# Stick-breaking head by head, and the latents' up-projections ahead of its output projection, in a two-block transformer kernel

**Profiler page.** One profiled execution on the slowest core, in us unless ns is written; L12 is line 12 of the kernel. 1 busy time (PEld: TensorE's weight loads), 2 busy tenths in 40 slices (PEclk: granted clock), 3 DMA queues, 4 the chain that ended last, 5 costly groups with the idle time before them and its releaser, 6 DMA issues.

```text
span 2729.0 us, 33054 instructions
## 1 busy us (share of the span) xinstructions
PE 2592.2 (95%) x12109; PEld 2142.2 (78%) x12109; DVE 1691.5 (62%) x2227; ACT 1180.0 (43%) x1506; POOL 149.2 (5%) x211
## 2 busy tenths in 40 slices
PE   3999996959989999999999999999999999999998
PEld 3878885747878888888888888878878888888886
DVE  6888987788867764545445565457654545454444
ACT  2543434334454444444334544534454444444443
POOL 1211110111101100000000000000000000000000
PEclk9999998989999999999999999999999999999999
DMA  8988892846958866666655656531366666665554
GB/s 303 332 282 273 298 313 98 293 144 223 322 159 281 278 206 192 185 192 200 192 193 190 190 162 183 179 117 47 120 189 186 191 187 190 189 188 185 194 194 158
DMA packets 269003, 559.41 MB, mean 205 GB/s; under 512 B 22784, under 2 KB 24528, under 8 KB 268240
## 3 DMA queue, kind: packets, MB, share of 16 engines
q1 hardware_dynamic: 235216, 453.57, 53.2%
q0 software_dynamic: 26752, 96.48, 10.7%
q10 hardware_dynamic: 6912, 7.73, 0.8%
HBM read 555.60 MB, written 2.11 MB: 204 GB/s over the span
## 4 chain that ended last, share of the span: by engine, by line
PE 91%; DVE 5%; issue 1%; DMA 1%; ACT 1%; SPq 0%; DVEq 0%; ACTq 0%
PE ps L462 55%; PE ps L467 28%; DMA ada_raw<-in_w_ada 1%; PE ps L498 1%; DVE acc L338 1%; PE ps L2311 1%; PE ps L1398 1%; PE ps L354 1%; PE ps L2167 1%; DVE acc_odd L338 1%; DVE w_lo L431 0%; PE ps L2340 0%; PE ps L276 0%; PE ps L2322 0%; ACT w_hi L402 0%
## 5 line engine op out<-in xcount | busy, mean ns | idle before, releaser
L431 DVE TENSOR_TENSOR w_lo<-raw,w_hi 128x1024 fp32r<-128x1024 f32 x846 | 1033.6, 1223 | 848.4 <-PE ps L467 773.1
L402 ACT ACTIVATE w_hi<-raw 128x1024 fp32r<-128x1024 f32 x846 | 893.5, 1062 | 1165.6 <-PE ps L467 439.7
L462 PE MATMUL ps<-w_hi,xt_hi 128*128 128x512 f32 x2496 | 987.8, 396 | 14.8 <-ACT w_hi L402 10.6
L462 PE MATMUL ps<-w_hi,xt_lo 128*128 128x512 f32 x2496 | 976.0, 391 | 0.0
L467 PE MATMUL ps<-w_lo,xt_hi 128*128 128x512 f32 x2496 | 669.3, 390 | 0.3 <-DVE w_lo L431 0.3
L462 PEld LDWEIGHTS ps<-w_hi,xt_hi 128*128 128x128 f32 x2496 | 470.8, 189 | 115.7 <-issue 11.2
L467 PEld LDWEIGHTS ps<-w_lo,xt_hi 128*128 128x128 f32 x2496 | 469.5, 188 | 100.2 <-DVE w_lo L431 1.4
L462 PEld LDWEIGHTS ps<-w_hi,xt_lo 128*128 128x128 f32 x2496 | 471.2, 189 | 94.7
L462 PE MATMUL ps<-w_hi,ht_hi 128*128 128x512 f32 x704 | 274.7, 390 | 0.0
L462 PE MATMUL ps<-w_hi,ht_lo 128*128 128x512 f32 x704 | 274.0, 389 | 0.0
L467 PE MATMUL ps<-w_lo,ht_hi 128*128 128x512 f32 x704 | 188.2, 389 | 0.0
(11 more groups left out here) (359 smaller groups left out, 1582.4 us busy)
## 6 DMA issues: line engine op xcount, KB each, us to landing
raw<-in_w_in SPq DMA_DIRECT2D x208, 512.0 KB, 4.6
raw<-in_w_ffn_in SPq DMA_DIRECT2D x176, 512.0 KB, 3.8
ada_raw<-in_w_ada POOLq DMA_DIRECT2D x128, 512.0 KB, 5.6
raw<-in_w_ffn_out SPq DMA_DIRECT2D x88, 512.0 KB, 4.6
raw<-in_w_gate SPq DMA_DIRECT2D x88, 512.0 KB, 3.7
raw<-in_w_up SPq DMA_DIRECT2D x88, 512.0 KB, 4.4
raw<-in_w_down SPq DMA_DIRECT2D x88, 512.0 KB, 4.3
raw<-in_w_out SPq DMA_DIRECT2D x64, 512.0 KB, 4.4
```

What stands on the lines that cost most here:

```text
L402: act.activation(w_hi[:, w % HI, :, :], raw[:, w % RAW, :, :], ACT.Copy).then_inc(hi_ready, 1)
L431: dve.tensor_tensor(w_lo[:, w % LO, :, :], raw[:, w % RAW, :, :], w_hi[:, w % HI, :, :].bitcast(F32), ALU.subtract).then_inc(raw_used, 1)
L462: pe.matmul(bank[t][:, :], g.lhs(part, g.k0 + 2 * s + k, t), w_hi[:, w % HI, k, :], start=(s == 0 and k == 0 and part == 0), stop=False)
```

**Timings so far.**

- median of three runs: 2732.0 us (2729.41 to 2737.89)
- the profiled execution: 2730.92 us, its span 2729.0 us
- busy, share of the span: PE 95%, DVE 62%, ACT 43%, POOL 5%
- DMA: 559.41 MB, 205 GB/s on average
- `w_proj_sb`, `w_uq`, `w_ukv`: from 477.5 to 569.35 us
- MLA's output projection starts: 632.82 us

**Computes.**

```python
h = _rms(x, g_norm1) * (1 + sc1) + sh1
proj = h @ w_in
c_q, c_kv, k_pe, q_sb, k_sb, v_sb, gl_a, gl_b = jnp.split(proj, ...)   # 512, 512, 64, 3 x 1024, 2 x 2048
q = (_rms(c_q, g_q_latent) @ w_uq).reshape(B, S, 8, 192)
kv = (_rms(c_kv, g_kv_latent) @ w_ukv).reshape(B, S, 8, 128 + 128)
k_nope, v = kv[..., :128], kv[..., 128:]
k = jnp.concatenate([k_nope, k_pe_h], axis=-1)                         # one k_pe for all heads
q = _rms(q, g_q_head);  k = _rms(k, g_k_head)
q, k = (concatenate([a[..., :128], _rope(a[..., 128:], pos)]) for a in (q, k))
y_a = causal softmax attention of q, k, v, scale 192 ** -0.5           # "MLA"
z = q_sb @ k_sb * 128 ** -0.5                                          # stick-breaking, 8 heads
log_beta = log_sigmoid(z)
log_one_minus = where(mask, log_sigmoid(-z), 0)
tail = reversed exclusive cumsum of log_one_minus over the keys
y_b = where(mask, exp(log_beta + tail), 0) @ v_sb
merged = sigmoid(gl_a) * (y_a @ w_proj_mla) + sigmoid(gl_b) * (y_b @ w_proj_sb)
x = x + gt1 * (merged @ w_out)
```

**Patch.** Stick-breaking: each head has a bank of its own for z and for the tail (`ps[h]`), so PE waits for no copy. Absolute value, exp and log run on ACT head by head, in place in `mz`; the tail sums now include the key itself, with negated matrices (`neg_upto`, `neg_ones`), so that one DVE instruction per head before them and one behind them do. The sigmoids of the gates (`gates_piece`) leave this stretch, as does the latents' norm, which stands ahead of it. Of eight `ada` slots, three lie behind the copies, three between the arguments (`SB_SLOTS`), and none behind.

The order of the products becomes `w_uq`, `w_ukv`, `w_proj_sb`, for SP's loads too. Beside them run the pieces that `heads_...` did: beside `w_uq` the sines, the sigmoids in four quarters, the shared key's squares and its rotation; beside `w_ukv` q's squares by head with ACT's own sum, and q's rotation in four steps; beside `w_proj_sb` k's squares, the sums, the roots, the scaling of k, and the twelve turns, of which ACT takes the first four. q is no longer multiplied by its norm: the attention's Exp has it in its scale, and the negated maximum in the factor it is multiplied with. In MLA the pipeline is one head deeper, with four score banks and four probability buffers. The `stations` change with it.

```diff
-            pe.wait_ge(turn_scaled, turn_sb.at + 2 * (h // 2) + 2)
-            if h - 3 > 0:
-                pe.wait_ge(z_copied, h - 3)
-            b = ps_gemm[h % 4]
+            pe.wait_ge(turn_scaled, turn_sb.at + (2 * (h // 2) + 2 if h < 5 else 8))
+            b = ps[h]
...
+            pe.wait_ge(m_ready, h + 1)
+            b = ps[h]
+            pe.matmul(b[:, 0:SEQ], neg_upto[:, :], soft(h)[:, 0:SEQ], start=True, stop=False)
+            pe.matmul(b[:, P:SEQ], neg_ones[:, :], soft(h)[:, SEQ:BL], start=False, stop=True)
+            pe.matmul(b[:, SEQ:BL], neg_upto[:, :], soft(h)[:, SEQ:BL], start=True, stop=True).then_inc(tail_filled, 1)
...
+        dve.memset(neg_ones[:, :], -1.0).then_inc(neg_ready, 1)
+        dve.scalar_tensor_tensor(neg_upto[:, :], const[:, C_AFTER:C_AFTER + P], -1.0, ident, ALU.mult,
+                                 ALU.subtract).then_inc(neg_ready, 1)
...
+            dve.tensor_copy(zs[:, h, :], ps[h][:, 0:BL]).then_inc(z_copied, 1)
+        ada.multiply(dve, 3)
...
+            dve.wait_ge(z_log, h + 1)
+            dve.wait_ge(z_copied, h + 1)
+            dve.scalar_tensor_tensor(soft(h), zs[:, h, :], 0.0, soft(h), ALU.max, ALU.add).then_inc(m_ready, 1)
+        for h in range(H):
...
+            dve.tensor_tensor(zs[:, h, :], zs[:, h, :], ps[h][:, 0:BL], ALU.add).then_inc(arg_ready, 1)
+            if h in SB_SLOTS:
+                ada.multiply(dve, SB_SLOTS[h])
...
+        act.wait_ge(turn_scaled, turn_sb.end)
+        for h in range(H):
+            act.wait_ge(z_copied, h + 1)
+            act.activation(soft(h), zs[:, h, :], ACT.Abs).then_inc(z_abs, 1)
+            act.wait_ge(z_abs, h + 1)
+            act.activation(soft(h), soft(h), ACT.Exp, scale=-1.0).then_inc(z_exp, 1)
+        for h in range(H):
+            act.wait_ge(z_exp, h + 1)
+            act.activation(soft(h), soft(h), ACT.Ln, bias=ones[:, 0:1]).then_inc(z_log, 1)
...
+    def gates_piece(act, i):
+        if i == 0:
+            act.wait_ge(evac_done, g_in2.c + 1)
+        c0, c1 = ((GB0, NIN), (GA0, GB0))[i // 2]
+        act.activation(proj[:, i % 2, c0:c1], proj[:, i % 2, c0:c1], ACT.Sigmoid).then_inc(gates_ready, 1)
...
+    SB_SLOTS = {0: 1, 2: 1, 4: 1}
...
+    g_uq.needs, g_ukv.needs = turn_lat[0].ready, turn_lat[1].ready
...
+        if u == 0 and j is None:
+            nc.vector.wait_ge(gates_ready, 4)
+            nc.vector.wait_ge(evac_done, g_ukv.c + g_ukv.n)
...
+    def head_square(act, i):
...
+        h, t = divmod(i % 16, T)
+        src, w = (q4[:, t, h, :], HQ) if i < 16 else (k4[:, t, h, :], P)
...
+        act.wait_ge(sq_ready, T + i - 1)
+        act.activation(sq_junk[:, i % 2, 0:w], src, ACT.Square,
+                       accum_out=hstat[:, i // 16, 8 * t + h:8 * t + h + 1]).then_inc(sq_ready, 1)
...
+        dve.tensor_scalar(hstat[:, 2, :], hstat[:, 4, :], mla_scale, None, ALU.mult).then_inc(hn, 1)
+        dve.tensor_scalar(hstat[:, 3, :], hstat[:, 4, :], -mla_scale, None, ALU.mult).then_inc(hn, 1)
...
+    def keys_scaled(dve, t):
+        dve.tensor_tensor(k4[:, t], k4[:, t], hs(5)[:, t, :, None].broadcast_to([P, 8, P]), ALU.mult
+                          ).then_inc(heads_ready, 1)
...
+    def rope_keys_scaled(dve):
+        dve.wait_ge(roped_k, 7)
+        dve.tensor_tensor(rope_k[:, :, :, :], rope_k1[:, :, None, :].broadcast_to([P, T, 8, ROPE]),
+                          hs(5)[:, :, :, None].broadcast_to([P, T, 8, ROPE]), ALU.mult).then_inc(heads_ready, 1)
...
+    def rope_queries(dve, step):
...
+        if step == 0:
+            dve.wait_ge(evac_done, g_uq.c + g_uq.n)
+            dve.tensor_tensor(rope_q[:, :, :, :], q4[:, :, :, P:HQ],
+                              brd[:, 0:64][:, None, None, :].broadcast_to([P, T, 8, ROPE]), ALU.mult).then_inc(roped_q, 1)
...
-    turn_qk = Plain([qk_unit(q_dst, qn_src, u, colb[:, 60:61]) for u in range(4)]
-                    + [qk_unit(k_dst, kn_src, u, colb[:, 61:62]) for u in range(4)]
-                    + [qk_unit(q_dst, pe_src(0), u, None) for u in (4, 5)]
-                    + [qk_unit(k_dst, pe_src(8), u, None) for u in (4, 5)])
...
+    pe_src = lambda src: (lambda t, m: src(t)[:, P * (m - 8):P * (m - 7)])
+    by_act = lambda act, dst, bank: act.activation(dst, bank[:, :], ACT.Copy, scale=colb[:, 60:61])
+    by_dve = lambda dve, dst, bank: dve.tensor_scalar(dst, bank[:, :], colb[:, 61:62], None, ALU.mult)
...
+    turn_qk = Units([qk_unit(q_dst, qn_src, u, by_act) for u in range(4)]
+                    + [qk_unit(q_dst, pe_src(lambda t: proj[:, t, 0:512]), u, plain) for u in (4, 5)]
+                    + [qk_unit(k_dst, kn_src, u, by_dve) for u in range(4)]
+                    + [qk_unit(k_dst, pe_src(lambda t: proj[:, t, 512:1024]), u, plain) for u in (4, 5)])
...
-                if 2 * (h - 2) > 0:
-                    pe.wait_ge(p_exp, 2 * (h - 2))
-                b, r = ps_gemm[h % 3], slice(64 * (h % 2), 64 * (h % 2) + 64)
+                if h == 2:
+                    pe.wait_ge(evac_done, g_psb.c + 4)
+                if h >= 4:
+                    pe.wait_ge(p_exp, 2 * (h - 3))
+                b, r = s_bank(h), slice(64 * (h % 2), 64 * (h % 2) + 64)
...
-            if 2 <= i < H + 2:
-                h = i - 2
+            if 3 <= i < H + 3:
+                h = i - 3
...
+                dve.wait_ge(hn, 5)
                 dve.wait_ge(s_max, 3 * h + 2)
-                dve.tensor_scalar(mst[:, 1, 2 * h:2 * h + 2], mst[:, 0, 2 * h:2 * h + 2], -mla_scale, None,
+                dve.tensor_tensor(mst[:, 1, 2 * h:2 * h + 2], mst[:, 0, 2 * h:2 * h + 2], hs(3)[:, :, h],
...
+            if i in MLA_SLOTS:
+                ada.multiply(dve, 1)
...
-                    act.activation(pbuf[:, h % 3, lo:up], ps_gemm[h % 3][:, lo:up], ACT.Exp,
-                                   bias=mst[:, 1, 2 * h + t:2 * h + t + 1], scale=mla_scale,
+                    act.activation(pbuf[:, h % 4, lo:up], s_bank(h)[:, lo:up], ACT.Exp,
+                                   bias=mst[:, 1, 2 * h + t:2 * h + t + 1], scale=hs(2)[:, t, h:h + 1],
...
-    stations += [(None, 0, 0, 8)]
-    stations += [(g_psb, u, s, 1 if s < 3 else 0) for u in range(4) for s in range(4)]
-    stations += [(g_uq, u, s, 1 if u < 2 else 0) for u in range(3) for s in range(2)]
-    stations += [(g_ukv, u, s, 1 if u < 3 else 0) for u in range(4) for s in range(2)]
-    stations += [(None, 0, 1, 10)]
-    stations += [(g_pmla, u, s, 1 if s > 1 else 0) for u in range(4) for s in range(4)]
-    stations += [(g_out, u, s, 1 if s < (6, 5, 5, 0)[u] else 0) for u in range(4) for s in range(8)]
+    stations += [(None, 0, 0, 6)]
+    stations += [(g_uq, u, s, 1) for u in range(3) for s in range(2)]
+    stations += [(g_ukv, u, s, 1 if u in (0, 3) else 0) for u in range(4) for s in range(2)]
+    stations += [(g_psb, u, s, 1 if 4 * u + s in (0, 1, 2, 3, 4, 5, 8) else 0) for u in range(4) for s in range(4)]
+    stations += [(None, 0, 1, 7)]
+    stations += [(g_pmla, u, s, 1 if s > (0, 0, 1, 1)[u] else 0) for u in range(4) for s in range(4)]
+    stations += [(g_out, u, s, 1 if s < (7, 6, 6, 5)[u] else 0) for u in range(4) for s in range(8)]
...
+    def up_act(eng, u, s):
+        n = 2 * u + s
+        if n == 0:
+            rope1_scalar(eng)
+        if 1 <= n <= 4:
+            gates_piece(eng, n - 1)
+        if n == 5:
+            pe_squares(eng)
+    def up_dve(eng, u, s):
         if (u, s) == (1, 0):
+            rope_key(eng)
+    g_uq.beside.act, g_uq.beside.dve = up_act, up_dve
+    def ukv_act(eng, u, s):
+        n = 2 * u + s
+        for i in ((), (), (0, 1, 2), (3, 4, 5), (6, 7, 8), (9, 10, 11), (12, 13), (14, 15))[n]:
+            head_square(eng, i)
+    def ukv_dve(eng, u, s):
+        if 2 <= 2 * u + s <= 5:
+            rope_queries(eng, 2 * u + s - 2)
+    g_ukv.beside.act, g_ukv.beside.dve = ukv_act, ukv_dve
+    K_SQUARES = {0: 3, 1: 3, 2: 3, 4: 3, 5: 2, 6: 2}
+    FILLS = {2: (0,), 3: (1,), 4: (2,), 5: (3,), 6: (4,), 7: (5,), 11: (6, 7), 12: (8, 9), 13: (10,), 14: (11,)}
+    def psb_pe(eng, u, s):
+        n = 4 * u + s
+        if n == 4:
             gate_tensor(eng, 0)
...
+        for v in FILLS.get(n, ()):
+            if v == 4:
+                eng.wait_ge(roped_q, 7)
+            if v == 6:
+                eng.wait_ge(heads_ready, 2)
+            if v == 10:
+                eng.wait_ge(heads_ready, 3)
+            turn_qk.fill(eng, v)
+    def psb_act(eng, u, s):
+        n = 4 * u + s
+        for i in range(K_SQUARES.get(n, 0)):
+            head_square(eng, 16 + i + sum(K_SQUARES.get(m, 0) for m in range(n)))
+        for v in FILLS.get(n - 1, ()):
+            if v < 4:
+                turn_qk.take(eng, v)
+        if n == 7:
+            gate_store(eng, 0)
+        if n == 8:
+            heads_root(eng)
+    def psb_dve(eng, u, s):
+        n = 4 * u + s
+        if n == 6:
             gate_vector(eng, 0)
...
+        if n == 7:
+            heads_sums(eng)
+        if n == 9:
+            heads_inverse(eng)
```

(64 more changed lines are left out.)

238 lines of the change are left out of this document (92 added, 146 removed).

**Effect.** New time over old: 0.9821, so faster.

The changed kernel took 2685.4 us (median of four runs, 2681.0 to 2687.5) against 2733.7 of the kernel before in the same session: 0.9821, with a 95% interval of 0.9800 to 0.9842. Run once more later beside other kernels it took 2685.6 us, 0.9834 (0.9821 to 0.9847). The forecast was 2685. A figure such as 0.9821 is the ratio to the kernel before, run beside it, here and in the experiments.

What follows compares the result with a forecast made beforehand. It took a serial chain on DVE, in three holes where PE stands still, as the bound. Terms -3.8 - 10.4 + 0 - 34.0 + 0 + 1.5 = -46.7 took 2730.9 to 2684 profiled, 2685 median; range 2677 to 2704.

Steps and rivals of the forecast that it cites:

- Stick-breaking by head, -3.8: Narrow product to first tail: softplus by head on ACT starts the tails at about 441.2 instead of 445.06, 3.8 us won.
- To the first up-projection, -10.4: Values' end to first up-projection: `ada` multiplies and latents' norm leave, turns run at full clock, 10.4 us won.
- q's steps, 18.7, bound by ACT: q's six up-projection steps: ACT's splits, sines, gates and an evacuation make them 18.7 us instead of 16.3.
- PE's low clock at the start lies under ACT's lag: Start of q's steps: PE's clock of 0.57 adds nothing, as ACT lags anyway.
- kv's 21.8, output projection 51.0: kv's eight steps 21.8 us; output projection's sixteen, with twelve fills, 51.0, nothing added for DVE's thickest steps (1.7 without cover).
- Norms, rotation, turns, -34.0: Ahead of MLA: this work moves under the projections and q's norm into Exp's scale, 34.0 us go.
- MLA, 0: MLA stays bound by DVE with the same multiplies, reductions and scalings; the extra stage only delays PE; no gain.
- More loads in w_out, +1.5: Eight of ten moved `ada` loads fall to w_out; cost taken as 1.5 us, 14 if the DMA is full.
- The clock came up: Rival: small waits keep PE at the lower clock through the projections, 2.28 us more per step, up to 2753; chance 0.04.
- no wait stands ahead of the scores: Rival: the chain only moves, 40 of 47 us return as one wait ahead of MLA, 2725; chance 0.03.
- Abs and Exp alternate without a load between them: Rival, stick-breaking: Abs doesn't share Exp's table, 15 more loads, 19 us, 2704; chance 0.03.
- the pause behind a load: Rival: a pause as long as each table load follows it, 5.1 us on four loads, 2690; chance 0.02.

Runs made afterwards that it cites:

- e4: Changed kernel, eight banks kept, but stick-breaking's softplus in two wide halves on DVE and ACT as before; 2689.4 us, 0.9851.
- e2: Changed kernel with the latents' norm put behind stick-breaking's values again; 2693.7 us, 0.9861.
- e3: Changed kernel with the three `ada` multiplies between stick-breaking's arguments moved behind its last `yt_lo` on DVE; 2691.9 us, 0.9854.
- e8: Changed kernel plus PE products nobody reads, ahead of the tails and behind both rounds of the latents' turns; 2682.4 us, 0.9804.
- e9: Kernel of e8 with three of ACT's four gate pieces moved out of q's steps to kv's and the output projection's; 2680.0 us, 0.9821.
- e5: Changed kernel plus two 128x1536 products on DVE ahead of the keys' scaling, the work of q's norm as a product; 2688.6 us, 0.9821.
- e6: Changed kernel with each of the twelve turns taken in the step of its fill instead of one step later; 2701.7 us, 0.9875.
- e1: Changed kernel with MLA's squares, q's rotation, sums, root, scaling and turns in series behind stick-breaking's output projection; 2696.4 us, 0.9871.
- e7: Changed kernel with MLA's seven `ada` multiplies in DVE's iterations 0 to 6 instead of 1 to 7; 2683.6 us, 0.9806.
- e10: Kernel of e9 with e7's order, q's first weight split ahead of the turns of kv's latents, and four unread products left out; 2680.2 us, 0.9807.
- e12: Kernel of e10 with nine more PE products that nobody reads, placed in MLA where PE waits; 2678.7 us, 0.9795.

**Why the prediction was right, step by step.**

- *Stick-breaking by head, -3.8.* Right: -4.0, and e4 gives +3.7 for undoing it. The tails and values were forecast unchanged; they were, within what the clock makes of them (15.22 and 14.00 us for the same code).
- *To the first up-projection, -10.4.* Right in size (-10.5), and e2 and e3 show both parts on the path.
- *q's steps, 18.7, bound by ACT.* Right in size (18.9 and 19.5 up to kv's first product). "PE's low clock at the start lies under ACT's lag" can't be read from the profile, where PE never waits and the first step takes 4.4 us at 0.65; e8 shows it, as lifting the clock alone wins nothing there. ACT was not the only bound, as e9 shows: PE's own work and clock stood at the same height.
- *kv's 21.8, output projection 51.0.* 21.8 and 50.3: a fill took 0.44 instead of 0.54. "Nothing for them" held, but with little to spare (e5) and only by the distance of one step (e6).
- *Norms, rotation, turns, -34.0.* Right in size (-35.0 and -34.4 with the projections). Not all of it is hiding: e1 shows a chain of 18.8 us instead of 34.1 in series, and placing it beside the projections then won 13.2 net. The rest, some 6 us, lies in the projections: without fills their thirty steps take 85.3 us in e1, and they took 91.9 before, where PE waited three times for a weight split, 4.0 us in all:

```profile
527.88 1.20 PE L467 MATMUL ps<-w_lo,lat_hi 128*128 128x512 f32 x4 [0.70 <-DVE w_lo L431]
544.89 0.47 PE L462 MATMUL ps<-w_hi,lat_hi 128*128 128x512 f32 x1 [1.42 <-ACT w_hi L402]
565.35 1.21 PE L467 MATMUL ps<-w_lo,lat_hi 128*128 128x512 f32 x4 [1.86 <-DVE w_lo L431]
```

  These waits are gone. The prediction has that in its sum (91.5 with the fills inside) without naming it, and no run undoes the order of the products, the `carried` evacuations or the `stations` one by one, so which of them did it is not shown.
- *MLA, 0.* Wrong: +3.1 to +3.2 up to w_out. "The extra stage only delays PE" left out that the value products now have two banks for `yt_lo` where three were, and that the first `yt_lo` stands behind an `ada` multiply; e7 takes that wait away and 1.1 us with it. Nearly all the rest is the lower clock, 1.6 us, which came in both profiles and not in those of e2, e3 and e6, with the same code there: 78.3. Why it came is open. Exp with a scale from memory is also longer than in the row that the prediction shows (0.55 us for 256 columns instead of 0.47); the Trainium skill, ScalarE: Activation LUTs, "What ACT_TABLE_LOAD costs", states some 0.09 for each such operand, and the trace agrees. No run undoes that alone.
- *More loads in w_out, +1.5.* Too high: +0.1 to +0.2 from there to the end. The row of w_out shows more traffic than the earlier trace rows, below the 372 GB/s of the full row, and PE never waits for a load (its one wait, 2.3 us for DVE's `xt_lo`, was 1.0 before; it lies above the 2 us that the prediction gave as a sign, but has nothing to do with a load):

```profile
630.23:717.23 87.00, 84.67 (x398) 69.96 (x397) 79.74 (x106) 36.34 (x45) 17.32 (x24) 1.00 0.94 331
```

- *The rivals.* The clock came up at the second step of q's, no wait stands ahead of the scores, and Abs and Exp alternate without a load between them. The timeline of ACT also answers the pause behind a load:

```profile
427.19 0.52 ACT L775 ACTIVATE mz<-zs 128x384 f32<-128x384 f32 x1 [6.57 <-DVE zs L754]
427.73 1.28 ACT L777 ACT_TABLE_LOAD   x1
429.02 0.52 ACT L777 ACTIVATE mz<-mz 128x384 f32<-128x384 f32 x1
...
436.34 1.28 ACT L780 ACT_TABLE_LOAD   x1
437.64 4.16 ACT L780 ACTIVATE mz<-mz,const 128x384 f32<-128x384 f32 x8
```

The load starts within 0.02 us of the last activation's end, and the next activation starts 0.01 to 0.02 behind the load. The drain of 1.38 us that the Trainium skill, ScalarE: Activation LUTs, "What ACT_TABLE_LOAD costs", adds does not show here; the measurement decides.

That the total came out within 1 us is partly luck: the 3 us that MLA got too little stand against 1.3 to 1.4 too much for w_out and 0.7 to 2.5 for the projections and tails, and against what differs between executions.

**What to carry to other kernels.**

Here work was hidden beside a pipelined product because the engine that does it did not have to wait inside its step: fill in one step, take in the next. Without that step of distance it cost 14.9 us. Before counting on such cover, sum the other engine's work over the few steps that hold most of it; 3.4 us more on DVE cost 3.1 here, with idle time of DVE only two steps further on. And a profile in which PE is always busy doesn't say that PE is the bound: where its clock is low, another engine may stand just beneath, and what is won from the one is lost to the other.

**What was not expected of the hardware.**

In MLA and right behind it the granted clock falls to the lower level for a few microseconds in some executions and not in others of the same code (78.3 us up to w_out in e2, e3 and e6; 79.7 to 80.0 in the two executions of the changed kernel and in e1, e4, e5, e8 and e9), though no single wait of PE there is over 2.3 us. Ahead of the tails, products that nobody reads went with a clock of 1.00 in all four kernels that have them (e8, e9, e10, e12): tails and values took 13.1 us there, and 13.9 to 15.4 in the others. For MLA there is one profile, and no more is shown.
